# Two-layer hybrid backbone on eight cores: the first loads and the set-up work in another order

## The chip, the cores and the metric

The kernel is one program for one Trainium2 chip and runs on all 8 of its NeuronCores, each with other data. Nothing is exchanged between cores. Its time is the device time of the slowest core, in microseconds (us). Each core has TensorE (PE in the profile), VectorE (DVE), ScalarE (ACT), GpSimd (POOL) and SyncE (SP), and 16 DMA engines. Two of the engines issue DMAs here: SP (the profile's queue q1, hardware_dynamic) and POOL (q0, software_dynamic).

## What is computed

Two trunk layers over 32 context sequences of 256 tokens and 4 latent sequences of 1024. A core has 1536 tokens of 1024 features. Both layers begin in the same way:

```python
m = silu(cond) @ w_mod + b_mod            # modulation: shift, scale, gate (3 x 1024)
h = ln(x) * (1 + scale) + shift
```

Layer 0 then takes `proj = h @ w_in` and cuts it into u, z_a, q, k, v and z_b. Rotary embedding turns q and k, which go into a differential attention. u goes into a bidirectional diagonal state-space model with 64 groups:

```python
dt = exp(log_dt);  mag = exp(lr * dt)
ar, ai = mag * cos(li * dt), mag * sin(li * dt)
fr, fi = ((ar - 1) * lr + ai * li) / den, (ai * lr - (ar - 1) * li) / den
bbr, bbi = fr * br - fi * bi, fr * bi + fi * br
# linear recurrence over time with (ar, ai), input matrix bbr/bbi, output matrix c_re/c_im
```

Layer 1 is a Fourier token mixing. Each layer ends in `LN(alpha * x + gate * out)`. The gate rows of the modulation are used only there.

## The kernel before, in words

The order of work is written out by hand: five functions (`pe_program`, `act_program`, `dve_program`, `pool_program`, `sp_program`) hold the instructions of one engine each, and an engine runs its list in order. `q.wait_ge(label)` holds an engine until the work with that label is done. A DMA with a wait ahead of it holds every later DMA of the same queue.

The stages that matter here, all before or in layer 0's first stage:

- **Loads.** SP loads `cond`, the identity, `log_dt` (LDT), four tiles of tokens `xin` (128 tokens x 1024, 512 KB each; there are four buffers, so tile tt waits until tile tt-4 is normalised), then the state-space tables lam_re (LR), lam_im (LI), the four lq/lk rows (`lq`), then `pswap` (psw, the swap matrix of the rotary step), `h0`, `keep`, `subg`, `bglu`, `bfno`, `Dcol`, the six bias rows `bmod`, the tokens 4 to 11, and the tables b and c. POOL loads the rotary tables and then weights of 128 x 4096 into a ring of five slots `wr`, in order; a slot is loaded again when the matmuls that read it are done.
- **`ln_in`** (DVE and ACT): statistics of 12 token tiles on DVE (`stats`, L1071 and L1073), `scale_shift` (L1076, L1078), and on ACT the square root (L733) and the normalised tile `xn` (L737).
- **`prep_small`** (DVE): all powers of the state matrix, 64 columns wide, from LR, LI, dt and `lq`; ACT does its exponentials and sines in `prep_tables` and copies the powers in `prep_powers`. The end of `prep_small` scales the table B (4 + 2 operations of 128 x 1024); its scratch tiles lie in the `xin` buffers.
- **Modulation rows**: `mod_row(0, n)` on PE, 8 matmuls each, n = 0 to 3 shift and scale, n = 4 and 5 gate; `mod_v` adds the bias on DVE, `mod_col` (PE) and `mod_c` (DVE) turn rows 0 to 3 into columns.
- **`ln(0)`** (PE, transposes) with `ln_out` (ACT, DVE) gives the modulated, transposed tokens `hT`.
- **`first_stage`**: eight rounds gq. In each, PE computes six blocks of q or k (`qk`, L316) with the rotary step (`rope` on DVE, `rot` on PE), builds the state-space operators for 8 groups (`p_ops`, `q_ops`, `m_ev` on DVE, `w_t`, `m_op` on PE), and then, in rounds 0 to 3, the projection u (`u_proj`, L351 and L353).

Of the kernel before, what the change touches and what calls it, by code (L numbers as in the profile page):

```python
# [248 lines left out]
def pe_program(q, e, K):  # L249
# [44 lines left out]
    turn = [0]

    def bank3(*lab):

        b = turn[0] % 3
        turn[0] += 1
        K.table[("bank",) + lab] = b  # L300
        take(b)
        return b

# [763 lines left out]
def dve_program(q, e, K):  # L1067
# [558 lines left out]
def sp_program(q, e, K, dma):  # L1626
# [116 lines left out]
    for nm, t in (("psw", K.pswf), ("h0", K.h0), ("keep", K.keep), ("subg", K.subg), ("bglu", K.bglu), ("bfno", K.bfno), ("Dcol", K.Dcol)):  # L1743
        src = dr[{"psw": "pswap", "Dcol": "ssm_d"}.get(nm, nm)]
        e.dma_start(out=t[:], in_=src).then_inc(*dma.up(nm, nm))
    for n in range(6):
# [312 lines left out]
```

## Time and profile before

| | us |
|---|---|
| runs of the kernel before | 2352.75, 2399.51, 2414.37 (median 2399.51) |
| profiled execution, its own time | 2350.14 |
| its span, slowest core (core 5) | 2348.6 |
| spans of the 8 cores | 2331.2 to 2348.6 |
| granted TensorE clock, mean of a core | 0.775 to 0.781 |
| busy: PE / DVE / ACT / POOL | 1572.9 / 1272.1 / 816.1 / 84.0 |

The span is from the first to the last instruction of the core; 1.5 us lie around it. Busy times of engines overlap, so they don't add up to the span. Windows and starts are in us from the start of the span, on core 5.

### The profile page before, as it was taken

The page shows a single profiled execution, that of the slowest core. Times are in us where ns is not written, and L with a number is a line of the kernel's source. Part 1 is how long each engine was busy: PE and PEld are TensorE (multiplying, and loading weights), DVE is VectorE, ACT ScalarE, POOL GpSimd, SP SyncE. Part 2 cuts the span into 40 slices and gives each one's busy share as a digit, 9 for nine tenths or more (in the row PEclk, how much of TensorE's full clock was granted, in tenths as well). Part 3 has the DMA queues.
Part 4 walks back from the last instruction along what each step waited for, and adds up shares of the span by engine and source line. Part 5 has one row for each costly group of instructions (what it writes and reads, how often), then busy time and mean ns, then how long its engine had stood idle before and what let it go on. Part 6 is the DMA issues. An engine that isn't in the chain of part 4 may idle for free.

```text
span 2348.6 us, 26820 instructions; the slowest of 8 cores (2331.2 to 2348.6 us)
## 1 busy us (share of the span) xinstructions
PE 1572.9 (67%) x8264; PEld 796.1 (34%) x8264; DVE 1272.1 (54%) x2446; ACT 816.1 (35%) x1596; POOL 84.0 (4%) x126
## 2 busy tenths in 40 slices
PE   1127787859506500756666676659479999999976
PEld 0023443324204200423344343334134444444433
DVE  0266547558777876367767767757721110111158
ACT  1252322233107100547666666652243332111111
POOL 0000000003000000100000000000000000000000
PEclk9659888879758855875555555569789999999988
DMA  8901323449303100653112222112610000122253
GB/s 145 215 1 49 91 60 93 126 128 182 104 0 92 47 0 4 151 112 79 30 29 46 47 42 48 30 50 97 148 47 19 19 19 18 30 44 45 45 134 135
DMA packets 81019, 164.36 MB, mean 70 GB/s; under 512 B 37296, under 2 KB 43056, under 8 KB 74224
## 3 DMA queue, kind: packets, MB, share of 16 engines
q0 software_dynamic: 23568, 61.95, 16.4%
q1 hardware_dynamic: 57312, 100.71, 13.5%
q8 instruction: 70, 1.15, 0.2%
q14 instruction: 69, 0.57, 0.1%
HBM read 169.63 MB, written 51.79 MB: 94 GB/s over the span
## 4 chain that ended last, share of the span: by engine, by line
PE 40%; DVE 35%; issue 11%; DMA 6%; ACT 5%; SPq 2%; DVEq 1%; POOL 0%; ACTq 0%; POOLq 0%
PE m_ps L679 7%; DVE m_q L1314 4%; DVE m_zz L1312 4%; DVE m_X L1316 4%; DVE m_X L1376 4%; PE m_ps L606 4%; PE m_ps L672 4%; PE m_ps L526 3%; DVE m_X L1113 3%; PE m_ps L510 3%; DMA m_X<-xin 3%; DVE m_nmx L1362 2%; PE m_ps L638 2%; PE m_ps L639 2%; DVE m_stats L1071 2%
## 5 line engine op out<-in xcount | busy, mean ns | idle before, releaser
L725 ACT ACTIVATE m_Y<-m_ps 128x640 bf16<-128x640 bf16 (+4 forms) x304 | 190.0, 654 | 382.2 <-PE m_ps L526 139.7
L1362 DVE TENSOR_REDUCE m_nmx<-m_ps 128x1 f32<-128x1280 f32 (+1 forms) x192 | 216.4, 1132 | 94.3 <-PE m_ps L510 57.5
L919 ACT ACTIVATE m_X<-m_ps,m_nmx 128x1280 bf16<-128x1280 f32 (+1 forms) x192 | 199.7, 1040 | 17.0 <-DVE m_nmx L1362 16.2
L725 ACT ACTIVATE m_X<-m_ps 128x128 f32<-128x128 f32 (+4 forms) x264 | 115.1, 462 | 219.0 <-PE m_ps L639 93.1
L510 PE MATMUL m_ps<-m_X 68*128 68x512 bf16 (+1 forms) x384 | 155.1, 539 | 41.3 <-ACT m_X L919 38.5
L526 PE MATMUL m_ps<-m_identb,m_X 128*128 128x128 bf16 x704 | 86.8, 297 | 130.8 <-DVE m_X L1376 116.0
L679 PE MATMUL m_ps<-m_X,m_wr 128*128 128x512 bf16 x768 | 173.6, 379 | 0.0
L1476 DVE SCALAR_TENSOR_TENSOR m_Y<-m_ps,m_bfno,m_X 128x512 bf16<-128x512 f32 x48 | 36.0, 751 | 245.9 <-PE m_ps L679 245.9
L476 PE MATMUL m_ps<-m_identf,m_X 128*96 128x128 f32 x8 | 2.8, 428 | 230.1 <-DVE m_X L1316 229.5
L1468 DVE CAST m_U<-m_ps 128x512 bf16<-128x512 f32 x48 | 33.1, 692 | 192.9 <-PE m_ps L617 192.9
L526 PEld LDWEIGHTS m_ps<-m_identb,m_X 128*128 128x128 bf16 x704 | 65.5, 133 | 176.1 <-issue 175.9
L1376 DVE SCALAR_TENSOR_TENSOR m_X<-m_X,m_cmb 128x1280 bf16<-128x1280 bf16 (+1 forms) x96 | 114.8, 1196 | 10.3 <-DVE m_cmb L1372 0.5
L1314 DVE TENSOR_TENSOR m_q<-m_a,m_zz 128x128 f32<-128x128 f32 (+1 forms) x256 | 98.9, 386 | 27.0 <-DVE m_zz L1312 0.8
L679 PEld LDWEIGHTS m_ps<-m_X,m_wr 128*128 128x128 bf16 x768 | 75.2, 98 | 90.6
L316 PE MATMUL m_ps<-m_H,m_wr 128*128 128x512 bf16 x384 | 102.3, 423 | 1.8 <-ACT m_H L745 1.6
L1013 ACT ACTIVATE m_X<-m_ps 128x512 f32<-128x512 f32 x48 | 28.7, 597 | 214.1 <-PE m_ps L672 214.1
L1312 DVE TENSOR_TENSOR m_zz<-m_X 128x64 f32<-128x64 f32 (+1 forms) x256 | 85.5, 334 | 29.3 <-ACT m_Y L725 2.2
L1316 DVE TENSOR_TENSOR m_X<-m_q 128x64 f32<-128x64 f32 (+1 forms) x256 | 85.3, 333 | 26.8
L542 PE MATMUL m_ps<-m_X,m_Y 128*128 128x128 bf16 x704 | 93.7, 308 | 7.9 <-ACT m_Y L725 6.5
L1113 DVE TENSOR_TENSOR m_Y<-m_ps,m_Y 128x512 bf16<-128x512 f32 x64 | 40.3, 683 | 105.9 <-PE m_ps L316 105.8
L638 PE MATMUL m_ps<-m_Y,m_U 128*128 128x512 bf16 x256 | 97.0, 379 | 0.2 <-ACT m_X L725 0.2
L639 PE MATMUL m_ps<-m_Y,m_U 128*128 128x512 bf16 x256 | 97.0, 379 | 0.0
(184 smaller groups left out, 2731.4 us busy)
## 6 DMA issues: line engine op xcount, KB each, us to landing
m_X<-xin SPq DMA_DIRECT2D x24, 512.0 KB, 8.3
m_wr<-wmod POOLq DMA_DIRECT2D x12, 1024.0 KB, 22.2
m_wr<-win_e POOLq DMA_DIRECT2D x12, 1024.0 KB, 12.3
m_wr<-win_o POOLq DMA_DIRECT2D x8, 1024.0 KB, 17.0
m_wr<-wfno POOLq DMA_DIRECT2D x8, 1024.0 KB, 9.9
nk<-m_X SPq DMA_DIRECT2D x24, 256.0 KB, 2.1
nv<-m_Y SPq DMA_DIRECT2D x24, 256.0 KB, 2.9
zs<-m_Y SPq DMA_DIRECT2D x16, 384.0 KB, 2.5
```

The costliest lines, as they stand in the source:

```text
L510: mm = e.matmul(K.bank(3 * m, 3)[:, c0:c0 + n], lhsT=Qt[0:68, qs], rhs=Kt[0:68, c0:c0 + n], start=True, stop=True)
L526: mm = e.transpose(K.bankb(b)[:, k * 128:(k + 1) * 128], K.Pm[i % 2][0][:, kb * 128:(kb + 1) * 128], K.identb[:])
L638: e.matmul(K.bank(b), lhsT=ucs[:, tl, cc], rhs=K.CL[:, tl, ks], start=(tl == 0), stop=False)
L639: mm = e.matmul(K.bank(b), lhsT=ucs[:, tl, ss], rhs=K.SL[:, tl, ks], start=False, stop=(tl == 7))
L679: mm = e.matmul(K.bank(b), lhsT=wf[:, kt, (ot % 2) * 128:(ot % 2 + 1) * 128], rhs=K.mixedT[:, kt, ts], start=(kt == 0), stop=(kt == 15))
L725: e.activation(out=out, in_=in_, func=AF.Copy, scale=scale).then_inc(*q.up(*label))
L919: e.activation(out=K.Pm[i % 2][m][:, 0:n], in_=K.bank(3 * m, 3)[:, 0:n], func=AF.Exp, bias=K.nmx[:, c:c + 1], scale=1.0, accum_out=K.Z[:, ...
L1312: e.tensor_tensor(out=zz, in0=K.Xp[:, :, :, ls, k], in1=K.Xp[:, :, :, ls, k + 1], op=ALU.add).then_inc(*q.up())
L1314: e.tensor_tensor(out=K.q12[:, :, :, :, 0:nl], in0=K.a8[:, :, :, :, 0:nl], in1=zz2, op=ALU.mult).then_inc(*q.up())
L1316: e.tensor_tensor(out=K.Xp[:, :, :, ls, k + 1], in0=K.q12[:, 0, :, :, 0:nl], in1=K.q12[:, 1, ::-1, :, 0:nl], op=ALU.add).then_inc(*q.up())
L1362: e.reduce_max(out=K.nmx[:, c:c + 1], in_=K.bank(3 * m, 3)[:, 0:256 if kind else 1280], axis=AX.X, negate=True).then_inc(*q.up("nm", i, m))
L1376: e.scalar_tensor_tensor(out=P0, in0=P1, scalar=K.cmb[:, c:c + 1], in1=P0, op0=ALU.mult, op1=ALU.add).then_inc(*q.up("A", i))
```

## The change

Seven things are done:

1. SP's list: LDT, LR, LI and the four `lq` rows come directly behind `cond`, ahead of the identity and the tokens 0 to 3; b follows the tokens 0 to 3; `pswap` and the small tables come behind the tokens 4 to 11.
2. DVE does `prep_small` first, then the identity cast, then `ln_in`. ACT does `prep_tables` and `prep_powers` ahead of its `ln_in`. A scratch tile of `prep_small` moves from the `xin` buffers to `zz`, which takes away a wait.
3. The scaling of B is a function of its own, `prep_b`, behind `ln_in`; behind it comes round 0's `p_ops`, and then the modulation.
4. Only rows 0 to 3 of the modulation are computed at the start. The gate rows 4 and 5 are computed in rounds 2 and 3 of the first stage, in a bank of the rotation `bank3`, behind `m_op`.
5. POOL's list: modulation weights 0 to 3, wq 0, rotary tables, wu 0, wq 1, wu 1, gate weights 4 and 5, and then wk 0 as before.
6. The gate rows go to memory (`gate_row`) in rounds 2 and 3, and ACT no longer waits for them in `w_ev`.
7. The tile of bias row 5 lies elsewhere.

The core of the diff:

```diff
@@ pe_program
             w_t(gq)
             m_op(gq)
+            if gq in (2, 3):
+                mod_row(0, gq + 2)
@@
-    for n in range(6):
+    for n in range(4):
         mod_row(0, n, n)
@@ act_program
-        else:
-            q.wait_ge("gw", 0, 4)
-            q.wait_ge("gw", 0, 5)
@@
-    q.wait_ge("bglu")
-    ln_in()
     prep_tables()
     prep_powers()
+    ln_in()
+    q.wait_ge("bglu")
     ln_out(0)
@@ dve_program
-        lprod = K.T[0][:, 0:128].rearrange("q (a n) -> q a n", a=2)
-        q.wait_ge("xn", 0, 11)
+        lprod = K.zz[:].rearrange("q r g l -> q (r g l)")[:, 0:128].rearrange("q (a n) -> q a n", a=2)
@@
+    def prep_b():
+        S = K.sm
+        q.wait_ge("xn", 0, 11)
         q.wait_own()
         q.wait_ge("BR")
         q.wait_ge("BI")
@@
         for gq in range(8):
-            p_ops(gq)
+            if gq:
+                p_ops(gq)
@@
                 m_ev(gq - 1)
+            if gq in (2, 3):
+                mod_v(0, gq + 2)
@@
+    prep_small()
     q.wait_ge("ident")
     e.tensor_copy(out=K.identb[:], in_=K.identf[:]).then_inc(*q.up("identb"))
+    ln_in()
     q.wait_ge("psw")
...
-    ln_in()
-    prep_small()
-    for n in range(6):
+    prep_b()
+    p_ops(0)
+    for n in range(4):
         mod_v(0, n)
@@ pool_program
+    for n in range(4):
+        load(("wmod", 0, n), dr["wmod"][0, n], 8, 512, ("mod", 0, n))
+    load(("wq", 0), dr["win_e"][4], 8, 512, ("qk", "q", 3, 2))
     e.dma_start(out=K.ropeC, in_=dr["ropeC"]).then_inc(*dma.up("ropeC", "ropeC"))
     e.dma_start(out=K.ropeS, in_=dr["ropeS"]).then_inc(*dma.up("ropeS", "ropeS"))
-    for n in range(6):
+    load(("wu", 0), dr["win_e"][0], 8, 512, ("um", 0, 7, 1))
+    load(("wq", 1), dr["win_e"][5], 8, 512, ("qk", "q", 7, 2))
+    load(("wu", 1), dr["win_e"][1], 8, 512, ("um", 1, 7, 1))
+    for n in (4, 5):
         load(("wmod", 0, n), dr["wmod"][0, n], 8, 512, ("mod", 0, n))
```

**SP's queue at the start.** First the kernel before:

```order
L1734 DMA m_cc<-cond 128x16
L1735 DMA m_identf<-ident 128x128
L1736 DMA m_X<-log_dt 128x64
L1738 DMA m_X<-xin 128x1024 x4
L1739 DMA m_X<-lam_re 128x64
L1740 DMA m_X<-lam_im 128x64
L1742 DMA m_lq<-lq 128x64
L1742 DMA m_lq<-lk 128x64
L1742 DMA m_lq<-lq 128x64
L1742 DMA m_lq<-lk 128x64
L1745 DMA m_pswf<-pswap 128x128
```

And the same place with the change:

```order
L1747 DMA m_X<-log_dt 128x64
L1748 DMA m_X<-lam_re 128x64
L1749 DMA m_X<-lam_im 128x64
L1751 DMA m_lq<-lq 128x64
L1751 DMA m_lq<-lk 128x64
L1751 DMA m_lq<-lq 128x64
L1751 DMA m_lq<-lk 128x64
L1752 DMA m_identf<-ident 128x128
L1754 DMA m_X<-xin 128x1024 x4
L1756 DMA m_Y<-b_re 128x1024
L1756 DMA m_Y<-b_im 128x1024
L1675 DMA m_Y<-bmod 2x512 x4
```

The six small tables stood behind the four token tiles and now stand ahead of them; `pswap` now comes behind all twelve.

**POOL's queue at the start** (`wmod` are modulation weights, `win_e` the others). Before:

```order
L1556 DMA m_Y<-ropeC 128x1024
L1557 DMA m_Y<-ropeS 128x1024
L1543 DMA m_wr<-wmod 128x4096 x5
L1543 DMA m_wr<-wmod 128x4096 [waits pe_done]
L1543 DMA m_wr<-win_e 128x4096 [waits pe_done] x11
```

With the change:

```order
L1552 DMA m_wr<-wmod 128x4096 x4
L1552 DMA m_wr<-win_e 128x4096
L1568 DMA m_Y<-ropeC 128x1024
L1569 DMA m_Y<-ropeS 128x1024
L1552 DMA m_wr<-win_e 128x4096 [waits pe_done] x3
L1552 DMA m_wr<-wmod 128x4096 [waits pe_done] x2
```

Five weights still start without a wait; the fifth is now wq 0, and the rotary tables stand behind them.

**DVE's list between the last token tile and the modulation.** Before, the last `scale_shift` and the begin of `prep_small`:

```order
L1076 RECIPROCAL m_rstd<-m_rstd 128x1
L1078 SCALAR_TENSOR_TENSOR m_nmr<-m_mv,m_rstd 128x1
L1113 TENSOR_TENSOR m_X<-m_X 128x64 x2
L1113 TENSOR_TENSOR m_X<-m_lq 128x64 x2
L1140 TENSOR_SCALAR m_X<-m_X 128x64
L1141 TENSOR_REDUCE m_lsum<-m_X 128x2
```

With the change, the same `scale_shift` and what follows it up to the modulation:

```order
L1077 RECIPROCAL m_rstd<-m_rstd 128x1
L1079 SCALAR_TENSOR_TENSOR m_nmr<-m_mv,m_rstd 128x1
L1491 CAST m_pswb<-m_pswf 128x128
L1493 TENSOR_SCALAR m_subg<-m_subg 128x1
L1114 TENSOR_TENSOR m_X<-m_Y,m_X 128x1024 x4
L1114 TENSOR_TENSOR m_Y<-m_X 128x1024 x2
L1207 TENSOR_TENSOR m_X<-m_Y 128x1024 x2
L1114 TENSOR_TENSOR m_X<-m_X 128x1024
L1207 TENSOR_TENSOR m_X<-m_Y 128x1024 x2
L1114 TENSOR_TENSOR m_X<-m_X 128x1024
L1085 TENSOR_TENSOR m_Y<-m_ps,m_Y 2x512 x4
```

The narrow operations of `prep_small` have gone ahead of the statistics; the cast of `pswap`, B and round 0's `p_ops` now stand between the statistics and the modulation.

## Rows read from the trace of the kernel before

**Rows 1.** The page: the chain that ended last, share of the span by engine

```profile
PE 40%; DVE 35%; issue 11%; DMA 6%; ACT 5%; SPq 2%; DVEq 1%; POOL 0%; ACTq 0%; POOLq 0%
```

**Rows 2.** Windows of the set-up: busy time by engine, clock, DMA share

```profile
core 5: us, PE busy (x) PEld busy (x) DVE busy (x) ACT busy (x) POOL busy (x), PEclk, DMA share, GB/s
0.00:50.00 50.00, 0.00 (x0) 0.00 (x0) 0.40 (x1) 3.04 (x4) 4.17 (x12) 1.00 0.91 163
68.00:116.00 48.00, 0.00 (x0) 0.00 (x0) 14.36 (x44) 12.48 (x17) 0.53 (x1) 0.54 0.99 222
```

**Rows 3.** Waits in 0 to 180 us: in total, times, longest

```profile
PE m_ps L271 <- DVE m_Y L1084: 88.8, 1, 88.8
DVE m_pswb L1482 <- DMA m_pswf<-pswap: 46.5, 1, 46.5
```

**Rows 4.** DVE in order of time: start, us, line and operation, idle before

```profile
53.06 1.29 DVE L1071 BATCH_NORM_STATS2 m_stats<-m_X 128x6 f32<-128x512 f32 x2 [0.26 <-DMA m_bfno<-bfno]
...
71.42 1.29 DVE L1071 BATCH_NORM_STATS2 m_stats<-m_X 128x6 f32<-128x512 f32 x2 [10.85 <-DMA m_X<-xin]
...
116.29 0.36 DVE L1113 TENSOR_TENSOR m_X<-m_lq 128x64 f32<-128x64 f32 x2 [1.65 <-ACT m_X L737]
...
145.86 1.34 DVE L1113 TENSOR_TENSOR m_X<-m_X 128x64 f32<-128x64 f32 x5 [0.24 <-DVE m_X L1113]
148.09 4.63 DVE L1113 TENSOR_TENSOR m_X<-m_Y,m_X 128x1024 f32<-128x1024 f32 x4 [0.88 <-ACT m_Y L725]
...
155.42 3.67 DVE L1084 TENSOR_TENSOR m_Y<-m_ps,m_Y 2x512 f32<-2x512 f32 x6 [0.24 <-DVE m_Y L1113]
```

**Rows 5.** PE in order of time, set-up and round 0

```profile
52.59 11.56 PE L263 MATMUL m_ps<-m_wr,m_sc 128*2 128x512 bf16 x40 [52.59 <-DVE m_pswb L1482]
...
173.87 5.30 PE L316 MATMUL m_ps<-m_H,m_wr 128*128 128x512 bf16 x16 [1.57 <-ACT m_H L745]
181.88 0.38 PE L307 MATMUL m_ps<-m_Y,m_identb 128*128 128x512 bf16 x1 [2.71 <-DVE m_Y L1113]
```

**Rows 6.** DMAs issued in 0 to 56 us: count, KB each, median us to landing

```profile
m_wr<-wmod POOLq DMA_DIRECT2D x5, 1024.0 KB, 32.0
m_lq<-lk SPq DMA_DIRECT2D x2, 32.0 KB, 42.1
m_X<-lam_re SPq DMA_DIRECT2D x1, 32.0 KB, 36.8
m_X<-lam_im SPq DMA_DIRECT2D x1, 32.0 KB, 42.2
```

**Rows 7.** When SP issued some of them: start, us of issue

```profile
5.72 0.67 SPq L1739 DMA_DIRECT2D m_X<-lam_re  x1
6.44 0.58 SPq L1740 DMA_DIRECT2D m_X<-lam_im  x1
...
58.20 0.36 SPq L1750 DMA_DIRECT2D m_X<-xin  x1
```

**Rows 8.** DMA packets of 36.2 to 42 us: packets, MB, share

```profile
q0 software_dynamic: 127, 0.91, 93.8%
q1 hardware_dynamic: 127, 0.03, 3.9%
```

**Rows 9.** A token tile's load in 1600 to 1660 us: to landing

```profile
m_X<-xin SPq DMA_DIRECT2D x7, 512.0 KB, 4.3
```

**Rows 10.** ACT around the token tiles

```profile
73.43 1.24 ACT L737 ACTIVATE m_X<-m_X,m_nmr,m_rstd 128x1024 bf16<-128x1024 f32 x1
...
113.82 2.37 ACT L737 ACTIVATE m_X<-m_X,m_nmr,m_rstd 128x1024 bf16<-128x1024 f32 x2 [0.17 <-DVE m_nmr L1078]
```

**Rows 11.** DVE in rounds 0 and 2 of the first stage

```profile
173.06 2.36 DVE L1203 TENSOR_TENSOR m_X<-m_Y 128x1024 f32<-128x1024 f32 x2
...
180.46 2.47 DVE L1113 TENSOR_TENSOR m_Y<-m_ps,m_Y 128x512 bf16<-128x512 f32 x4
...
306.62 1.29 DVE L1113 TENSOR_TENSOR m_Y<-m_ps,m_Y 128x512 bf16<-128x512 f32 x2 [14.50 <-PE m_ps L316]
```

More of the change, by code:

```diff
@@ L192, in __init__ @@
         self.fm = [Y[:, 24576 + i * 1536:26112 + i * 1536] for i in range(2)]
-        self.mrow0 = [Y[0:2, 12288 + i * 1024:13312 + i * 1024].bitcast(F32) for i in range(6)]
+        self.mrow0 = [Y[0:2, c:c + 1024].bitcast(F32) for c in (12288, 13312, 14336, 15360, 16384, 27648)]
         self.mrow1 = [Y[0:2, 17408 + i * 1024:18432 + i * 1024].bitcast(F32) for i in range(2)]
@@ L255, in take, with bank3, mod_row @@
                 q.wait_ge(*lab)
-    def mod_row(l, n, b):
+    turn = [0]
+    def bank3(*lab):
+        b = turn[0] % 3
+        turn[0] += 1
+        K.table[("bank",) + lab] = b
+        take(b)
+        return b
+    def mod_row(l, n, b=None):
+        if b is None:
+            b = bank3("mod", l, n)
         wv = K.wview(("wmod", l, n), 8, 512)
@@ L292, in ln @@
             q.wait_ge("hTB", l, kt)
[L294 to L302, printed above, removed]
     def rot(r):
@@ L1082, in mod_v @@
         q.wait_ge("bmod", l, n)
-        b = n if l == 0 else 7
+        b = 7 if l else n if n < 4 else K.bk("mod", 0, n)
         e.tensor_tensor(out=K.mrow(l, n), in0=K.bank(b)[0:2], in1=K.mrow(l, n), op=ALU.add).then_inc(*q.up("modv", l, n))
@@ L1555, in pool_program @@
     e.memset(K.mhalf[:], -0.5).then_inc(*q.up("mhalf"))
+    for n in range(4):
+        load(("wmod", 0, n), dr["wmod"][0, n], 8, 512, ("mod", 0, n))
+    load(("wq", 0), dr["win_e"][4], 8, 512, ("qk", "q", 3, 2))
     e.dma_start(out=K.ropeC, in_=dr["ropeC"]).then_inc(*dma.up("ropeC", "ropeC"))
     e.dma_start(out=K.ropeS, in_=dr["ropeS"]).then_inc(*dma.up("ropeS", "ropeS"))
-    for n in range(6):
+    load(("wu", 0), dr["win_e"][0], 8, 512, ("um", 0, 7, 1))
+    load(("wq", 1), dr["win_e"][5], 8, 512, ("qk", "q", 7, 2))
+    load(("wu", 1), dr["win_e"][1], 8, 512, ("um", 1, 7, 1))
+    for n in (4, 5):
         load(("wmod", 0, n), dr["wmod"][0, n], 8, 512, ("mod", 0, n))
-    for n in range(2):
-        load(("wq", n), dr["win_e"][4 + n], 8, 512, ("qk", "q", 4 * n + 3, 2))
-        load(("wu", n), dr["win_e"][n], 8, 512, ("um", n, 7, 1))
     for n in range(2):
@@ L1734, in sp_program @@
     e.dma_start(out=K.cc[:], in_=dr["cond"]).then_inc(*dma.up("cc", "cc"))
-    e.dma_start(out=K.identf[:], in_=dr["ident"]).then_inc(*dma.up("ident", "ident"))
     e.dma_start(out=K.LDT, in_=dr["log_dt"]).then_inc(*dma.up("LDT", "LDT"))
-    for tt in range(4):
-        e.dma_start(out=K.xin[tt], in_=dr["xin"][tt * 128:(tt + 1) * 128, :]).then_inc(*dma.up(f"xin{tt}", "xin", tt))
     e.dma_start(out=K.LR, in_=dr["lam_re"]).then_inc(*dma.up("LR", "LR"))
@@ L1742, in sp_program @@
         e.dma_start(out=K.lq[:, i, :], in_=dr[nm].partition_broadcast(128)).then_inc(*dma.up("lq", "lq"))
[L1743 to L1746, printed above, removed]
+    e.dma_start(out=K.identf[:], in_=dr["ident"]).then_inc(*dma.up("ident", "ident"))
+    for tt in range(4):
+        e.dma_start(out=K.xin[tt], in_=dr["xin"][tt * 128:(tt + 1) * 128, :]).then_inc(*dma.up(f"xin{tt}", "xin", tt))
+    for nm, t in (("BR", K.B[0]), ("BI", K.B[1])):
+        e.dma_start(out=t, in_=dr[{"BR": "b_re", "BI": "b_im"}[nm]]).then_inc(*dma.up(nm, nm))
+    for n in range(4):
         bmod(0, n)
@@ L1750, in sp_program @@
         e.dma_start(out=K.xin[tt % 4], in_=dr["xin"][tt * 128:(tt + 1) * 128, :]).then_inc(*dma.up(f"xin{tt % 4}", "xin", tt))
-    for nm, t in (("BR", K.B[0]), ("BI", K.B[1]), ("CR", K.Cc[0]), ("CI", K.Cc[1])):
-        src = dr[{"BR": "b_re", "BI": "b_im", "CR": "c_re", "CI": "c_im"}[nm]]
-        e.dma_start(out=t, in_=src).then_inc(*dma.up(nm, nm))
+    for nm, t in (("psw", K.pswf), ("h0", K.h0), ("keep", K.keep), ("subg", K.subg), ("bglu", K.bglu), ("bfno", K.bfno), ("Dcol", K.Dcol)):
+        src = dr[{"psw": "pswap", "Dcol": "ssm_d"}.get(nm, nm)]
+        e.dma_start(out=t[:], in_=src).then_inc(*dma.up(nm, nm))
+    for nm, t in (("CR", K.Cc[0]), ("CI", K.Cc[1])):
+        e.dma_start(out=t, in_=dr[{"CR": "c_re", "CI": "c_im"}[nm]]).then_inc(*dma.up(nm, nm))
     e.dma_start(out=K.maskF[:], in_=dr["maskF"]).then_inc(*dma.up("mask"))
     e.dma_start(out=K.maskB[:], in_=dr["maskB"]).then_inc(*dma.up("mask", "mask"))
-    gate_row(0, 4)
-    gate_row(0, 5)
+    bmod(0, 4)
+    bmod(0, 5)
     def tok_out(kind, n2, tt):
@@ L1779, in sp_program @@
             s_m(gq - 1)
+        if gq in (2, 3):
+            gate_row(0, gq + 2)
         if gq >= 4:
```

## The prediction

> **What bounds the kernel now.** I looked first at how the span divides [rows 1]: PE carries 40% of the chain, DVE 35%, and the rest is waiting. An edit of the set-up can only move the set-up and the first stage, so I read those alone. The windows [rows 2] say what the first 50 us are: DVE works 0.40 us of them, PE not at all, and the DMA engines are busy for 0.91 of the time. From 68 to 116 us DMA is at 0.99, DVE at 14 of 48 us. The waits [rows 3] name the two long ones: DVE stands 46.5 us for `pswap`, a table of 64 KB, and PE then stands 88.8 us between the modulation rows and the modulation columns. So the path is a line of four pieces, and the first real matmul (qk, L316) is its end, at 173.87 [rows 5]:
> (a) waiting for small tables until 53.06; (b) `ln_in`, 53.06 to 116.2, [rows 4, 10]; (c) `prep_small` with B, 116.29 to 155.4, DVE alone [rows 4]; (d) modulation, transposes, 155.42 to 173.87, which is 18.45 us [rows 4, 5].
> (b) waits for transfers with DVE mostly idle; (c) is 39 us of DVE work that needs no token. The change lays (c)'s first part over the waiting in (a) and takes weights out of (b).
>
> **When the tables land.** This is the term on which most hangs, because `prep_small` now starts the DVE list. LR was issued at 5.72 and took 36.8 us, so it landed at 42.5; LI, issued at 6.44, landed 42.2 us later, at 48.6 [rows 6, 7]. Each is 32 KB, and they are 6.1 us apart. The packet count shows why [rows 8]: between 36.2 and 42 us the two queues put through exactly 127 packets each, POOL's weights taking 93.8% of the engines' time and SP's table 3.9%. While weights are queued, a packet of SP's goes through per packet of POOL's; a DMA over 128 rows therefore costs as much as a weight's turn, however small it is. I take 6.3 us for a turn (the 6.1 us above and a little for the start of the stream).
> In the new order POOL has five weights and then two rotary tables; the stream can begin at about 3 us. SP has LDT (mostly ahead of the stream), LR, LI and four lq rows: six turns. Five turns of 6.3 us end at 34.5, the sixth is over beside the rotary tables, 2 to 3 us later. Tables complete at **37 us** (bounds: 10 us if small tables slip through in one or two turns, 51 us if they stay as late as the lk rows, 42.1 us on the way [rows 6] and just ahead of `pswap`, whose wait ended 1 us before 53.06 [rows 3, 4]). I take 37 because the rows on LR and LI are the same situation: small table, weights queued.
>
> **The Trainium skill on this queue.** The page "DMA: Bandwidth & Descriptors", section "Queues, rings and completion order", says that an engine goes round the queues but drains a whole packet, typically 9 to 17 descriptors, before it turns to the next. By that rule an engine's 8 rows of LR, and of LI, could pass in one turn; that is the rival "tables slip through" below. The trace speaks against it as a saving here: the counts on both queues are equal, and LR took a full turn.
>
> **prep_small.** From the first operation on lq at 116.29 to the end of the narrow operations (145.86 + 1.34) it took 30.9 us [rows 4]. It has the same operations; I take off 0.3 us since ACT's first exponentials are done before. It ends at 37 + 30.6 = 67.6; identity cast 0.4 us; `ln_in` starts at **T0 = 68**. ACT ends its copies of the powers 0.9 us after DVE (the wait ahead of 148.09, rows 4), inside DVE's first statistics. Tokens 0 to 3 land in 37 to 46 us, when no weight is queued any more: hidden.
>
> **ln_in.** Before, it took 53.06 to 116.19 (113.82 + 2.37), 63.1 us [rows 4, 10]. The tokens 4 to 11 wait for buffers. Before, tile 4 was issued at 58.20 [rows 7], 5.1 us after the start, and its statistics began at 71.42 [rows 4], so 13 us per load, with five weights queued beside it. Now no weight is queued, since POOL's next load waits for modulation row 0. An undisturbed load took 4.3 us [rows 9]. The loop is load 4.3, statistics of that tile, shift and `xn` of the tile before (71.42 to 73.43 + 1.24 = 3.3 us, rows 4 and 10), issue 0.2: 7.8 us for three tiles. Issues of 4, 5, 6 at T0 + 5.1, 7.0, 8.9; then 7 and 10 at 13 and 20.8, 8 and 11 at 15 and 22.8. Tile 11 lands at T0 + 27.1, and the last `xn` is 4.6 us after that (statistics 1.5, two shifts, two `xn` of 2.37 together [rows 4, 10]): **T0 + 31.7**, against 63.1. Bounds: 28 (DVE-bound, 12 x 1.9 + 5) and 50 us.
> `pswap` and the six small tables behind it are now issued after tile 11. They are short and nothing contends, so I put them at T0 + 28.5, and `ln_in` holds DVE until T0 + 29.7: hidden by 1 us. If they come later, PE's rows shift with them; see next.
>
> **B, p_ops, modulation.** B takes 7.1 us (148.09 to 155.2) and p_ops(0) 7.4 us (173.06 to 180.46) [rows 4, 11]: DVE reaches `mod_v` at T0 + 31.7 + 14.6 = T0 + 46.3. On PE 40 matmuls took 11.56 us, 2.3 us a row [rows 5], so four rows run from T0 + 30 to T0 + 39.3: hidden by 7 us of DVE work. p_ops(0) is thus on the path here; it is given back in part below. Then (d), unchanged, 18.45 us: the two `mod_v` fewer cost nothing, as PE's columns set that pace. First qk at T0 + 64.9 = **132.9**, against 173.87: 41.0 us earlier.
>
> **First stage.** Before, PE waited 2.71 us in round 0 at 181.88 for the rotary step behind p_ops(0) [rows 5]. DVE now gets there before the matmul: 2.5 us gained. Rounds 2 and 3 get a modulation row each on PE, 2.3 us, where PE sets the pace (DVE idles 14.50 us before 306.62, rows 11): 4.6 us lost. `mod_v` makes DVE wait until that row is done, with p_ops(gq+1) queued behind it; some 7 us late against 14.5 us of slack: nothing. The gate weight 5 has its slot when q 3 is done, some 90 us ahead of use; wu 0, wq 1, wu 1 are asked for at T0 + 32 to 39 and first used at T0 + 90. SP's `gate_row` waits for `mod_v` ahead of the next round's stores, which wait for later work anyway: nothing.
>
> **Sum.** 41.0 + 2.5 - 4.6 = 38.9 us. Span 2348.6 - 38.9 = 2309.7; with the 1.5 us around it **2311 us**, 1.7% less than the profiled execution's 2350.14. The median of the runs shown, 2399.51, lies 49 us above that execution, so a median after may lie as much above 2311. I forecast the time on the scale of the profiled execution. Below 2%, 47 us, is about what a measurement of this kernel can't tell from no change.
>
> **Rivals.**
> *Tables slip through.* If several small tables pass in a turn, they are complete by 10 to 20 us; then T0 is 41 to 51 and 17 to 27 us more are gained: 2284 to 2294. For it: small packets take next to no engine time [rows 8]. Against: LR, LI. This is the only way past 2%, apart from a sum that is off by 8 us. Chance 0.17.
> *Tables stay late, the change doesn't do what it says.* Were something ahead of them, so that they come at 51 us, T0 is 82: 2325. With `ln_in` slow as well (50 us, since all eight cores load tokens at once) 2343. Chance 0.20.
> *Slower, by the clock.* After the set-up PE holds 40% of the chain [rows 1], 940 us, paced by the granted clock, 0.775 on this core. A PE sequence that begins elsewhere, with rows added between bursts, may be granted less. It decides from 39 / 940 = 4.1%, a mean below 0.743, where the 8 cores lie between 0.775 and 0.781; at 0.72 the kernel would take 2311 + 940 x 0.076 = 2382. Chance 0.03.
> *The forecast*: 0.60, of which a tenth beyond 47 us.
>
> **Range and chances.** Low 2284, tables at 10 us. High 2372: the late case, 2325, with the 47 us by which a median may lie above. Faster by over 2%: 0.17 + 0.06 + 0.01 = 0.24. Slower by over 2%: 0.02. Within: 0.74.
>
> **What would show it.** Right: LR and LI land about 6 us apart, the lq rows near 37, no long gap in DVE from 37 to 98; token loads 4 to 11 land in 4 to 5 us; modulation rows near 98 to 107, done before DVE's `mod_v` near 114; first L316 near 133; two more groups of 8 matmuls in rounds 2 and 3. Wrong: `mod_v` waiting for PE (then `pswap` is late and each us counts), statistics waiting over 3 us a tile, or PE waiting for a weight slot in the first stage.

## The result, and the profile after

| | before | after |
|---|---|---|
| median of the runs, us | 2376.13 | 2320.68 |
| fastest to slowest of four | 2347.01 to 2414.37 | 2317.9 to 2409.06 |
| profiled execution, its own time | 2350.14 | 2317.9 |
| span of its slowest core | 2348.6 (core 5) | 2316.4 (core 4) |
| granted clock of the cores | 0.775 to 0.781 | 0.787 to 0.793 |

The ratio is **0.9869, 95% interval 0.9842 to 0.9897**: 1.3% faster, which stays within the 2% that is hard to tell from no change. The ratio is taken over undisturbed runs, and 2399.51 and 2414.37 of the kernel before and 2409.06 of the changed one aren't among them. The whole of it lies ahead of the first qk. Over the eight cores the median start of the first qk went from 175.0 to 141.0 us, 34.0 earlier; the median span went from 2343.1 to 2312.6, 30.5 shorter.

The windows of the set-up (columns as in [rows 2]) show the new order: waiting, `prep_small`, `ln_in`, then B, `p_ops` and modulation.

```profile
core 4: us, PE busy (x) PEld busy (x) DVE busy (x) ACT busy (x) POOL busy (x), PEclk, DMA share, GB/s
0.00:48.00 48.00, 0.00 (x0) 0.00 (x0) 0.64 (x4) 3.44 (x6) 4.17 (x12) 1.00 0.88 132
48.00:78.00 30.00, 0.00 (x0) 0.00 (x0) 22.50 (x132) 21.52 (x67) 0.00 (x0) 1.00 0.26 98
78.00:110.00 32.00, 1.12 (x3) 0.37 (x4) 20.88 (x64) 19.02 (x27) 0.00 (x0) 1.00 0.58 174
110.00:144.00 34.00, 24.57 (x159) 18.08 (x159) 21.56 (x28) 9.27 (x8) 2.12 (x4) 0.75 0.76 124
```

DVE did 0.40 us of work in the first 50 us before [rows 2], and 0.64 us in the first 48 now: the wait wasn't filled, another one took its place. The list of waits says which (compare [rows 3], where it was `pswap` with 46.5 us):

```profile
PE m_ps L275 <- ACT m_X L741: 108.9, 1, 108.9
DVE m_zz L1114 <- DMA m_lq<-lk: 26.3, 1, 26.3
DVE m_X L1114 <- DMA m_X<-lam_im: 21.0, 1, 21.0
```

DVE in order of time, which answers to [rows 4]:

```profile
21.03 0.36 DVE L1114 TENSOR_TENSOR m_X<-m_X 128x64 f32<-128x64 f32 x2 [21.03 <-DMA m_X<-lam_im]
...
47.73 0.36 DVE L1114 TENSOR_TENSOR m_zz<-m_lq 128x64 f32<-128x64 f32 x2 [26.34 <-DMA m_lq<-lk]
...
78.09 1.28 DVE L1072 BATCH_NORM_STATS2 m_stats<-m_X 128x6 f32<-128x512 f32 x2
...
86.89 1.29 DVE L1072 BATCH_NORM_STATS2 m_stats<-m_X 128x6 f32<-128x512 f32 x2 [1.31 <-DMA m_X<-xin]
...
108.29 0.23 DVE L1491 CAST m_pswb<-m_pswf 128x128 bf16<-128x128 f32 x1
...
110.26 4.63 DVE L1114 TENSOR_TENSOR m_X<-m_Y,m_X 128x1024 f32<-128x1024 f32 x4 [1.68 <-ACT m_X L741]
...
124.87 2.46 DVE L1085 TENSOR_TENSOR m_Y<-m_ps,m_Y 2x512 f32<-2x512 f32 x4
```

`prep_small` does two small operations at 21.03, then stands until the last `lq` row is there, at 47.73, and with the identity cast it takes 30.4 us from there. `ln_in` starts at 78.09 and takes 31.9 us, where it took 63.1 [rows 4, 10]; the first tile that comes through a reused buffer keeps the statistics waiting for 1.31 us, not 10.85 [rows 4]. The cast of `pswap` stands at 108.29 with no wait ahead of it. B and `p_ops` reach `mod_v` 14.6 us after 110.26.

The loads answer to [rows 6, 7]: first those issued in 0 to 60 us, then those in 83 to 106 us.

```profile
m_wr<-wmod POOLq DMA_DIRECT2D x4, 1024.0 KB, 21.6
m_lq<-lk SPq DMA_DIRECT2D x2, 32.0 KB, 38.0
m_X<-lam_im SPq DMA_DIRECT2D x1, 32.0 KB, 18.5
...
m_X<-xin SPq DMA_DIRECT2D x8, 512.0 KB, 4.4
m_pswf<-pswap SPq DMA_DIRECT2D x1, 64.0 KB, 4.9
```

The packets of 6 to 43 us answer to [rows 8]:

```profile
q0 software_dynamic: 764, 5.17, 91.7%
q1 hardware_dynamic: 762, 0.17, 3.4%
```

764 packets on one queue and 762 on the other: the two again went packet for packet. SP moved 0.17 MB in the time in which POOL moved 5.17 MB.

PE in order of time answers to [rows 5]:

```profile
108.88 9.92 PE L275 MATMUL m_ps<-m_wr,m_sc 128*2 128x512 bf16 x32 [108.88 <-ACT m_X L741]
...
125.68 6.95 PE L283 MATMUL m_ps<-m_identf,m_Y 2*128 2x2 f32 x32 [6.88 <-DVE m_Y L1085]
...
143.93 3.40 PE L318 MATMUL m_ps<-m_H,m_wr 128*128 128x512 bf16 x15 [1.79 <-ACT m_H L749]
...
253.91 3.57 PE L275 MATMUL m_ps<-m_wr,m_sc 128*2 128x512 bf16 x8
...
298.67 3.57 PE L275 MATMUL m_ps<-m_wr,m_sc 128*2 128x512 bf16 x8
```

The four rows are done at 118.8, some 6 us before `mod_v` at 124.87. PE then stands 6.88 us for the operators on DVE, where it stood 88.8 us before [rows 3]. The two gate rows are the last two lines, in rounds 2 and 3.

### The profile page after: what moved, and what is told of

Read it like the earlier page. It is cut to its first block, busy times and chain, and to the rows that moved or that the text cites. A ratio compares the mean times of both kernels' runs of the same rounds, so it can differ in the third digit from the quotient of the medians.

```text
span 2316.4 us, 26704 instructions; the slowest of 8 cores (2302.3 to 2316.4 us)
## 1 busy us (share of the span) xinstructions
PE 1564.1 (68%) x8158; PEld 795.4 (34%) x8264; DVE 1272.5 (55%) x2446; ACT 815.9 (35%) x1596; POOL 84.0 (4%) x126
## 3 DMA queue, kind: packets, MB, share of 16 engines
q1 hardware_dynamic: 57312, 100.71, 13.6%
## 4 chain that ended last, share of the span: by engine, by line
PE 42%; DVE 35%; issue 11%; DMA 6%; ACT 5%; DVEq 1%; SPq 0%; POOL 0%; ACTq 0%; POOLq 0%
PE m_ps L683 7%; DVE m_q L1321 4%; DVE m_zz L1319 4%; DVE m_X L1323 4%; DVE m_X L1383 4%; PE m_ps L610 4%; PE m_ps L676 4%; PE m_ps L530 3%; DVE m_X L1114 3%; PE m_ps L514 3%; DVE m_nmx L1369 3%; PE m_ps L643 2%; PE m_ps L642 2%; DVE m_stats L1072 2%; PE m_ps L621 2%
## 5 line engine op out<-in xcount | busy, mean ns | idle before, releaser
L275 PE MATMUL m_ps<-m_wr,m_sc 128*2 128x512 bf16 x96 | 31.3, 491 | 108.9 <-ACT m_X L741 108.9
L318 PE MATMUL m_ps<-m_H,m_wr 128*128 128x512 bf16 x370 | 100.5, 422 | 3.9 <-ACT m_H L749 1.8
L643 PE MATMUL m_ps<-m_Y,m_U 128*128 128x512 bf16 x256 | 97.1, 379 | 0.7
L595 PE MATMUL m_ps<-m_wr,m_Y 128*128 128x512 bf16 x376 | 86.5, 391 | 12.6 <-DMA m_wr<-wout_o 11.0
```

The costliest lines, as they stand in the source:

```text
L318: mm = e.matmul(K.bank(b), lhsT=wv[:, kt, (h % 4) * 128:(h % 4 + 1) * 128], rhs=K.hT[:, kt, tb * 512:(tb + 1) * 512], start=(kt == 0), sto ...
L643: mm = e.matmul(K.bank(b), lhsT=ucs[:, tl, ss], rhs=K.SL[:, tl, ks], start=False, stop=(tl == 7))
```

## The experiments

All compute the whole reference. Unless said otherwise, the diffs are against the changed kernel. "First qk" is the median over the eight cores of the time at which the first L316 (L318) begins, and "span" the median of their spans. The changed kernel has 141.0 and 2312.6.

| kernel | ratio to before, 95% | last lq row | `ln_in` starts | first qk | span |
|---|---|---|---|---|---|
| before | | 51.6 | 53.2 | 175.0 | 2343.1 |
| after | 0.9869 (0.9842 to 0.9897) | 45.2 | 75.6 | 141.0 | 2312.6 |
| e1_lq_late | 0.9760 (0.9743 to 0.9778) | 54.2 | 50.4 | 116.3 | 2286.7 |
| e2_w_after_tab | 0.9762 (0.9744 to 0.9779) | 12.2 | 42.7 | 112.8 | 2284.2 |
| e3_b_hold | 0.9878 (0.9857 to 0.9899) | 51.0 | 52.4 | 143.0 | 2310.2 |
| e4_tab_late | not taken | 52.6 | 83.0 | 148.4 | 2323.8 |
| e5_pops_back | 0.9858 (0.9839 to 0.9877) | 44.2 | 74.7 | 130.3 | 2305.7 |
| e6_gate_first | 0.9854 (0.9836 to 0.9872) | 44.7 | 75.2 | 139.3 | 2307.3 |
| e7_two_w | not taken | 25.0 | 55.5 | 120.1 | 2293.5 |
| e8_all | 0.9719 (0.9693 to 0.9744) | 57.1 | 36.1 | 109.7 | 2275.2 |
| e9_best | 0.9692 (0.9679 to 0.9706) | 72.6 | 36.4 | 99.8 | 2273.3 |
| e10_lam_later | 0.9664 (0.9650 to 0.9678) | 72.3 | 36.4 | 92.7 | 2266.3 |

From the first qk to the end (median span less median first qk) all of them need 2165.5 to 2175.4 us. So a step is judged by the first qk; a few us at the end can't be assigned. "First stage" below is the time from the start of the first qk matmul to the end of the last, again the median of the cores: 307.1 us before and 308.9 after.

**e1_lq_late: take the lq rows off the path.** Their DMAs go behind the tokens 0 to 3 and b, and the two things that need them, which no power of the state matrix uses, go out of `prep_small`:

```diff
@@ sp_program
     for nm, t in (("BR", K.B[0]), ("BI", K.B[1])):
         e.dma_start(out=t, in_=dr[{"BR": "b_re", "BI": "b_im"}[nm]]).then_inc(*dma.up(nm, nm))
+    for i, nm in enumerate(("lq1", "lk1", "lq2", "lk2")):
+        e.dma_start(out=K.lq[:, i, :], in_=dr[nm].partition_broadcast(128)).then_inc(*dma.up("lq", "lq"))
@@ dve_program
     e.tensor_copy(out=K.pswb[:], in_=K.pswf[:]).then_inc(*q.up("pswb"))
+    lam_sum()
...
     prep_b()
+    lam_out()
```

> Theory (turns): each small DMA of SP over 128 rows pays one turn of POOL's weight stream, 6.5 to 7.4 us, so the four lq rows held prep_small from 21 us (LI) to 45 to 48 us. With them behind the tokens, DVE's table work starts at LI, near 21 us, and ln_in near 51 instead of 75 to 78; first qk near 116 (median of the cores was 141.0), span 22 to 26 us shorter than the changed kernel, about 2290. Rival (broadcast): the lq rows are late because reading one row into 128 partitions is slow in itself, and LR and LI pay no turn: then the same gain here, but tokens 0 to 3 land as before near 50 to 55. Rival (clock or order elsewhere): first qk earlier, but the span moves less than half of it.

**e2_w_after_tab: take the weights away from the tables.** One wait ahead of POOL's first load:

```diff
+    q.wait_ge("lq")
     for n in range(4):
         load(("wmod", 0, n), dr["wmod"][0, n], 8, 512, ("mod", 0, n))
```

> POOL's first weight waits for the four lq rows; nothing else differs from the changed kernel. Theory (turns): without a weight stream all six tables land by 8 to 11 us; ln_in can start near 41; the stream now runs beside the tokens 0 to 3, 8.2 us a tile, so tile 3 lands near 50 and costs ln_in about 4 us; first qk near 110, span 28 to 34 us shorter than the changed kernel. Rival (broadcast slow in itself): the lq rows still take 20 us or more, ln_in starts near 60 or later. Rival (the stream is the bound): the weights start 8 us later and are waited for by PE, modulation row 3 or the first qk waits on its weight, and the gain is under 15 us.

The first qk came at 116.3 and 112.8, against 141.0. DVE's wait for the last table is the line to read; e1 and then e2:

```profile
21.17 0.36 DVE L1114 TENSOR_TENSOR m_X<-m_X 128x64 f32<-128x64 f32 x2 [21.17 <-DMA m_X<-lam_im]
```

```profile
6.29 0.36 DVE L1114 TENSOR_TENSOR m_X<-m_X 128x64 f32<-128x64 f32 x2 [6.29 <-ACT m_X L1019]
...
13.13 0.36 DVE L1114 TENSOR_TENSOR m_zz<-m_lq 128x64 f32<-128x64 f32 x2 [6.49 <-DMA m_lq<-lk]
```

In e1 LI is the last table for which DVE stands; the long wait for lq is gone. In e2 LI is there before ACT's exponential is done, and the wait for lq is 6.49 us instead of 26.34. Two quite different edits that each end the lq wait give 25 and 28 us: the landing of the lq rows held the path, and what held them was the weights. The rival of e1, that reading one row into 128 partitions is slow in itself and LR and LI pay no turn, would have let the tokens 0 to 3 land as before. By the median of the cores they landed from 34.5 to 48.5 us in e1 and from 48.6 to 53.5 in the changed kernel, while LR and LI stayed at 13.6 and 20.6. e2's forecast was a little too early: 8 to 11 us for the tables and 110 for the first qk, against 12.2 and 112.8.

**e7_two_w: how much each weight costs the tables.** Two weights start at once, the others wait:

```diff
     for n in range(4):
+        if n == 2:
+            q.wait_ge("lq")
         load(("wmod", 0, n), dr["wmod"][0, n], 8, 512, ("mod", 0, n))
```

> The changed kernel with POOL's third weight (and all behind it) waiting for the last lq row, so that only two weights are queued beside the tables. Theory (turns): LR and LI pay a turn each and land as in the changed kernel (near 14 and 21); the lq rows find no stream and follow within 3 to 5 us, 24 to 26 us, against 12.2 with none queued and 45.2 with five: the landing goes with the number of weights. ln_in starts 30.4 us after it, near 55; first qk near 120. Rival (a fixed cost of the lq rows): they land more than 10 us after LI.

The last lq row landed at 12.2 us with no weight queued (e2), at 25.0 with two, at 45.2 with five. That is some 6.5 us per weight, a turn of the queue for each. Times to landing of the small tables, e2 and then e7:

```profile
m_lq<-lk SPq DMA_DIRECT2D x2, 32.0 KB, 6.9
m_X<-lam_im SPq DMA_DIRECT2D x1, 32.0 KB, 3.1
```

```profile
m_lq<-lk SPq DMA_DIRECT2D x2, 32.0 KB, 18.2
m_X<-lam_im SPq DMA_DIRECT2D x1, 32.0 KB, 16.8
```

**e3_b_hold: only take the weights away from the tokens.** This is the kernel before with one wait in POOL's list, so that the weights that follow the first five don't load beside the tokens 4 to 11:

```diff
     for n in range(6):
+        if n == 5:
+            q.wait_ge("xn", 0, 11)
         load(("wmod", 0, n), dr["wmod"][0, n], 8, 512, ("mod", 0, n))
```

> The kernel before with one wait added: POOL's sixth weight and all behind it wait until token tile 11 is normalised. DVE's and SP's order are those of before. Theory (most of the gain is that no weight is loaded beside the tokens 4 to 11): ln_in shrinks from 63 to about 32 us, as in the changed kernel, first qk from 175.0 (median of the cores) to about 144, span 28 to 31 us shorter than before, so nearly the whole gain of the change from one wait. Rival (the gain is the table work laid over the first 50 us): ln_in stays above 50 us, first qk moves under 12 us, or the weights come late for the modulation rows and qk.

```profile
52.10 1.29 DVE L1071 BATCH_NORM_STATS2 m_stats<-m_X 128x6 f32<-128x512 f32 x2 [0.22 <-DMA m_bfno<-bfno]
...
60.88 1.29 DVE L1071 BATCH_NORM_STATS2 m_stats<-m_X 128x6 f32<-128x512 f32 x2 [1.27 <-DMA m_X<-xin]
...
85.75 0.36 DVE L1113 TENSOR_TENSOR m_X<-m_lq 128x64 f32<-128x64 f32 x2 [1.66 <-ACT m_X L737]
```

The tables come as late as before (DVE starts at 52.10, in [rows 4] at 53.06), but the token loop ends 33.6 us after it, not 63.1. The ratio, 0.9878, is that of the whole change, 0.9869: with `prep_small` where it was, one wait gives as much. The changed kernel has this gain without a wait of its own, since its `pswap` stands behind the tokens, PE's rows wait for it, and so no slot of the weights' ring comes free during `ln_in`: POOL's next weight is issued at 113.00.

**e4_tab_late: the change with the tables where they were**, behind the tokens 0 to 3:

```diff
     e.dma_start(out=K.LDT, in_=dr["log_dt"]).then_inc(*dma.up("LDT", "LDT"))
+    e.dma_start(out=K.identf[:], in_=dr["ident"]).then_inc(*dma.up("ident", "ident"))
+    for tt in range(4):
+        e.dma_start(out=K.xin[tt], in_=dr["xin"][tt * 128:(tt + 1) * 128, :]).then_inc(*dma.up(f"xin{tt}", "xin", tt))
     e.dma_start(out=K.LR, in_=dr["lam_re"]).then_inc(*dma.up("LR", "LR"))
```

> The changed kernel with SP's small tables behind the identity and the tokens 0 to 3, as before the change; DVE's order stays that of the change. Theory (turns): LR lands near 42 to 46, the last lq row at 50 to 53, 5 to 8 us later than in the changed kernel (45.2, median of the cores), as the stream ends near 45 to 49 anyway; first qk 5 to 8 us later than 141.0. So moving the tables ahead bought little and moving DVE's work much. Rival (tables first is what counts): first qk 20 us or more later.

The lq rows landed at 52.6 instead of 45.2, `ln_in` began 7.4 us later, and so did the first qk, 148.4. So "tables first" by itself is worth 7 us at the first qk, where e2, which takes the whole lq wait away, gives 28.

**e5_pops_back: round 0's `p_ops` back behind the modulation.**

```diff
         for gq in range(8):
-            if gq:
-                p_ops(gq)
+            p_ops(gq)
...
     prep_b()
-    p_ops(0)
```

> The changed kernel with round 0's p_ops back behind the modulation. Theory (my working): the 7.4 us of DVE leave the path ahead of mod_v, but PE's modulation rows (done 6.9 us before mod_v in the changed kernel) then are next late, so first qk comes 6.5 to 7.4 us earlier (near 134), and round 0 gets 2.5 to 3.5 us longer as before the change; net 3 to 5 us shorter. Rival: p_ops(0) is free where it stands, since the rows on PE would be waited for anyway; then first qk stays at 141 and the first stage gets 3 us longer.

```profile
106.98 9.93 PE L275 MATMUL m_ps<-m_wr,m_sc 128*2 128x512 bf16 x32 [106.98 <-ACT m_X L741]
116.84 4.47 PE L283 MATMUL m_ps<-m_identf,m_Y 2*128 2x2 f32 x32
```

The first qk came 10.7 us earlier, at 130.3, where 6.5 to 7.4 had been expected. It is more than the 7.4 us of `p_ops`, because the columns of the modulation (L283) took 4.47 us instead of 6.95, and `ln_in` had begun 0.9 us earlier (7.4 + 2.5 + 0.9 = 10.8). The columns do the same work in both; what differs is the granted clock. The windows of the columns (as in [rows 2]), in the change and then in e5:

```profile
125.68:132.63 6.95, 6.95 (x33) 6.93 (x34) 2.15 (x6) 0.00 (x0) 0.00 (x0) 0.50 1.02 150
```

```profile
116.84:121.31 4.47, 4.47 (x34) 4.45 (x34) 1.75 (x6) 0.00 (x0) 0.53 (x1) 0.81 1.02 167
```

In the change the columns begin 16.8 us after PE's first matmul and run wholly at the lower level, 0.50 (1.2 GHz); in e5 they begin 9.9 us after it, and the 0.81 says that for more than half of that time the 2.4 GHz level was still granted. The first stage took 310.5 instead of 308.9 us. The median span fell by 6.9 us, yet the ratio, 0.9858, lies within the interval of the change: a gain in the kernel's time isn't shown.

**e6_gate_first: the gate rows back at the start.** All six rows there, their weights ahead of wq 0, and `gate_row` back too:

```diff
-            if gq in (2, 3):
-                mod_row(0, gq + 2)
...
-    for n in range(4):
+    for n in range(6):
         mod_row(0, n, n)
```

> The changed kernel with all six modulation rows at the start, the gate weights ahead of wq 0 in POOL's queue, and no row in rounds 2 and 3. Theory: rows 4 and 5 run on PE beside p_ops(0) and cost at most 2 us before mod_v (the sixth weight, asked for when row 0 is done, takes 9 to 10 us); the first stage gets 6 to 7 us shorter, since a row in rounds 2 and 3 took 3.57 us of PE at the lower clock level; net 4 to 6 us shorter than the changed kernel. Rival: the first qk then waits for wq 0, which is no longer loaded early; it lands about 25 us after mod row 1, near 137 to 140, so first qk moves 0 to 3 us later.

```profile
106.68 10.21 PE L275 MATMUL m_ps<-m_wr,m_sc 128*2 128x512 bf16 x40 [106.68 <-ACT m_X L739]
121.44 3.57 PE L275 MATMUL m_ps<-m_wr,m_sc 128*2 128x512 bf16 x8 [4.55 <-DMA m_wr<-wmod]
124.94 6.98 PE L283 MATMUL m_ps<-m_identf,m_Y 2*128 2x2 f32 x32
```

PE waited 4.55 us for the sixth weight, which needs a slot; even so the first qk came 1.7 us earlier than in the change. The first stage took 305.1 us instead of 308.9, 3.8 less, where 6 to 7 had been expected. Moving the gate rows gained nothing at the start and cost 3.8 us in the stage; neither shows in the ratio.

**e8_all: e1, e5 and e6 together**, and POOL's first load behind LI, so that `prep_small` starts early:

```diff
+    q.wait_ge("LI")
-    for n in range(4):
+    for n in range(5):
         load(("wmod", 0, n), dr["wmod"][0, n], 8, 512, ("mod", 0, n))
```

> All together: lq rows behind the tokens, POOL's weights wait for LI only, p_ops(0) back in round 0, all six modulation rows at the start. Theory: LI lands near 6, ln_in starts near 37, tiles 4 to 6 are loaded beside the weight stream and cost it 5 to 8 us, first qk near 97 to 103; first stage 304 to 307 us. Span 42 to 46 us below the changed kernel, 2266 to 2272. Rival (the stream then bounds): the stream is stretched by the tokens and by waiting, PE's rows or wq 0 are late, and it ends no better than the two single edits, 2284.

```profile
59.55 1.29 DVE L1070 BATCH_NORM_STATS2 m_stats<-m_X 128x6 f32<-128x512 f32 x2 [15.83 <-DMA m_X<-xin]
```

`ln_in` began at 36.1 us, but then stood 15.83 us for the fifth token tile: the lq rows and the small loads, each a turn behind the weights, stood ahead of it in SP's queue. A wait removed at the start had come back one stage later; the first qk came at 109.7, not at 97 to 103 as expected.

**e9_best: clear the queues for the tokens.** Against e8, the lq rows go behind tile 11, wq 0 and the rotary tables wait for it, and the gate rows go back to rounds 2 and 3:

```diff
+    q.wait_ge("xn", 0, 11)
+    load(("wq", 0), dr["win_e"][4], 8, 512, ("qk", "q", 3, 2))
     e.dma_start(out=K.ropeC, in_=dr["ropeC"]).then_inc(*dma.up("ropeC", "ropeC"))
```

> Built from what e1, e2, e5 and e8 showed. POOL's first four weights wait for LI; wq 0 and the rotary tables wait until tile 11 is normalised; the lq rows come behind the small tables that follow tile 11; p_ops(0) is back in round 0; four modulation rows at the start, two in rounds 2 and 3. Theory (turns): LI lands near 6, ln_in starts near 36; four weights end near 44, so that only tile 4 shares its way with a weight and DVE's 15.8 us wait for tile 4 in e8 shrinks to under 4 us; ln_in takes 32 to 35 us; first qk 55.6 us after ln_in's start plus 1 to 3, near 93 (e8: 109.7); rest as in e5. Span near 2265, ratio to the kernel before 0.966 to 0.970. Rival: the set-up is then bound by something else (the modulation weights for PE, B, or wq 0, which is asked for near 69), first qk over 103 and no gain over e8.

```profile
45.83 1.29 DVE L1072 BATCH_NORM_STATS2 m_stats<-m_X 128x6 f32<-128x512 f32 x2 [1.95 <-DMA m_X<-xin]
...
72.43 0.36 DVE L1114 TENSOR_TENSOR m_zz<-m_lq 128x64 f32<-128x64 f32 x2 [5.69 <-DMA m_lq<-lk]
73.55 4.63 DVE L1114 TENSOR_TENSOR m_X<-m_Y,m_X 128x1024 f32<-128x1024 f32 x4 [0.28 <-DVE m_subg L1498]
```

The 15.83 us are 1.95. What is late next is the lq rows themselves, 5.69 us, with B queued behind their use on DVE. PE's columns stood behind DVE again and took 6.96 us, at a granted clock of 0.50. The first qk came at 99.8, where 93 had been expected; e10, without the two, comes to 92.7.

**e10_lam_later: the use of the lq rows behind B.** Against e9:

```diff
     e.tensor_copy(out=K.pswb[:], in_=K.pswf[:]).then_inc(*q.up("pswb"))
-    lam_sum()
...
     prep_b()
-    lam_out()
+    lam_sum()
     for n in range(4):
         mod_v(0, n)
+    lam_out()
```

> e9 with one step moved: DVE's sum over the lq rows stands behind B, not behind the pswap cast, and its last operation behind the modulation rows. In e9 the rows landed near 72.6 while tile 11 was normalised near 68, so DVE stood about 4 us for them ahead of B. Theory (a small table's landing decides only through what is queued behind its wait): the wait goes, mod_v comes 4 to 5 us earlier, where PE's rows (done 5.7 us before mod_v in e9) are just ready; first qk near 95 to 96 (e9: 99.8), span 3 to 5 us shorter, near 2269. Rival: PE's modulation rows or the first weight wq 0 (landed at 84 in e9) take the place, first qk within 1 us of e9.

```profile
68.33 4.63 DVE L1114 TENSOR_TENSOR m_X<-m_Y,m_X 128x1024 f32<-128x1024 f32 x4 [2.03 <-ACT m_X L741]
75.59 0.36 DVE L1114 TENSOR_TENSOR m_zz<-m_lq 128x64 f32<-128x64 f32 x2 [0.17 <-DVE m_Y L1114]
```

```profile
66.59 8.69 PE L275 MATMUL m_ps<-m_wr,m_sc 128*2 128x512 bf16 x32 [66.59 <-DVE m_subg L1497]
...
77.08 4.46 PE L283 MATMUL m_ps<-m_identf,m_Y 2*128 2x2 f32 x32 [1.80 <-DVE m_Y L1085]
```

The first qk came at 92.7, 7.1 us earlier than in e9, where 4 to 5 had been expected. B begins 5.2 us earlier, and the columns take 4.46 us instead of 6.96, as part of them now runs at the higher clock (0.84 over them). The ratio is 0.9664: 3.4% faster than the kernel before, and some 2% faster than the change (0.9664 / 0.9869 = 0.979).

## Why the prediction was right and wrong

**The failed step is "When the tables land".** The change went the way that was forecast, and 2320.68 lies in the range. But 37 us was forecast for the last table, and the last lq row landed at 47.6 us on the slowest core, 45.2 by the median. The mechanism held: one packet of SP's per packet of POOL's, 764 against 762, and the landing follows the number of weights (12.2, 25.0, 45.2 us with none, two and five). The size was off, in three terms. (Landing times here are of single DMAs on core 4, the issue plus the time to landing.) The first weight landed at 13.64 us, 12.1 us after its issue, where 3 + 6.3 = 9.3 had been assumed: 4.3 us. The four further weights landed 7.4 us apart ((43.29 - 13.64) / 4), not 6.3: 4.4 us. The sixth turn, beside the rotary tables, ended 4.3 us behind the last weight (43.29 to 47.63), not 2.5: 1.8 us; how much of that is the rotary table's and how much the row's own time isn't separated. Together 10.6 us, and the first qk on the slowest core came 11.0 us later than forecast (143.93 against 132.9). The 6.1 us between LR and LI [rows 6, 7] was one gap in a stream. In the same trace of the kernel before the five weights landed at 19.23, 27.45, 35.85, 42.05 and 48.49, 7.3 us apart on average: that would have been the better row, and it was there to be read. The sign that was named for a right forecast, no long gap in DVE from 37 us on, was absent: DVE had gaps of 21.03 and 26.34 us and started at 47.73.

**The other steps** up to the first qk held within 0.7 us: `prep_small` with the identity cast 30.4 us (31.0 forecast), `ln_in` 31.9 (31.7), a token load 4.4 (4.3), B and `p_ops` 14.6 (14.5), the rest to the first qk 19.1 (18.45). `pswap` was hidden as forecast. (By its own terms the forecast's 64.9 us behind T0 are 46.3 + 18.45 = 64.75, a slip of 0.15 us.)

**The rival "tables slip through"** is out. The Trainium skill, "DMA: Bandwidth & Descriptors", section "Queues, rings and completion order", has an engine drain a packet of 9 to 17 descriptors before it turns to another queue. Of such a saving this trace shows nothing: equal counts of packets, and LI 6.2 us after LR (20.94 against 14.70), a turn for each. The rival's price was about right, as e2 shows: with the tables at 12.2 us `ln_in` starts at 42.7 (41 to 51 worked out), and the first qk comes at 112.8, 20 us ahead of the forecast's 132.9, where 17 to 27 had been worked out. **"Tables stay late"**, 51 us and 2325 us, came nearer to the median of 2320.68 than the forecast, but by luck: nothing stood ahead of the tables, as it supposes; the turns were longer. **"Slower, by the clock"** is out. The mean clock of a core rose from 0.775 to 0.781 before to 0.787 to 0.793 after, but that is no faster PE: it comes from the set-up, where PE stands until 108.88 with 1.00 granted, and had 0.54 granted in 68 to 116 us before [rows 2]. From the first qk to the end the granted clock is 0.78 on the slowest core in both, and e3 has a mean of 0.778 to 0.782 with the same gain in time.

**The first stage.** Forecast was a net loss of 2.1 us; measured by medians it was 1.8 (307.1 to 308.9). Its terms came less close. Round 0, first qk to `u_proj`, fell from 25.6 to 22.3 us, 3.3 gained (2.5 forecast). The gate rows took 3.57 us each and not 2.3, 7.1 together, at a granted clock of 0.50 in both stretches; taking both out gave back 3.8 us (e6). `mod_v` kept DVE waiting for 7.65 us and nobody else, as forecast.

**`p_ops` on the path** was counted at 7.4 us and cost 10.7 (e5), since it also moves PE's columns behind the fall of the clock, where they take 2.5 us more. The prediction had (d) unchanged at 18.45 us, which held only because those columns ran at 0.50 before as well (6.96 us from 156.25).

**The sum.** Forecast 38.9 us, 1.7%; measured 32.2 on the slowest core and 30.5 by the median, 1.3%. At the first qk it was 34.0 by the median; of the 3.5 us lost behind it 1.8 are in the first stage. The rest lies in stages whose code did not change, about as much as kernels with the same code there differ by; where it went is open. Set beside the median of 2399.51 that stood ahead of it, 2311 promises 3.7%, nearly three times the 1.3% that came. That part of the miss is no mechanism: the forecast was on the scale of the profiled execution, 2350.14, as the prediction says, and there it promises 1.7%.

**What the gain is made of** was not in the prediction. It had `ln_in` 31.4 us shorter as one term of the chain, without seeing that this part alone would do: keeping weights away from the tokens gives 32.0 us at the first qk and 32.9 of span (e3, 2343.1 to 2310.2). With p_ops(0) behind the modulation the whole new order comes to 130.3 (e5), 12.7 us ahead of e3; 7.4 us of such a gain go with "tables first" (e4). p_ops(0) ahead of the modulation then takes 10.7 back (e5), which leaves the changed kernel 2.0 us ahead of e3 at the first qk and level with it in time.

## What to carry to other kernels

Ahead of a small table that work waits for, count the DMAs of the other queue that can start before it: here each cost it 6.5 us, and one wait on the queue of the bulk loads was worth as much as a new order of the whole set-up. Ask of each operand at the head of a list who really needs it: the lq rows served a scalar used much later, and held all of `prep_small`. When a wait goes, look at the same queue one stage on, since the loads that were moved stand somewhere (15.83 us in e8, 5.69 in e9).

## What the runs showed of the hardware

- While both queues had work, an SP packet of 256 bytes went with each POOL packet of 8 KB (764 and 762 packets in 6 to 43 us), so a table of 32 KB landed with a weight of 1 MB: LR at 14.70 and LI at 20.94, the weights at 13.64 and 20.76.
- Four rows of 256 bytes, each read into 128 partitions, took longer than tables of the same 32 KB even with no weight queued: on the slowest core of e2 LR and LI landed at 4.65 and 5.58 us, the four lq rows at 5.75, 8.55, 9.68 and 13.04. In e9 the table ahead of them landed at 65.30 and the last of them at 72.33.
- The 32 small matmuls of the modulation columns take 6.95 to 6.98 us where the granted clock over them is 0.50, the 1.2 GHz level (before, after, e6, e9), and 4.32 to 4.47 us where it is 0.81 to 0.84 (e5, e8, e10), that is, where they begin before the clock falls. A stand of PE directly ahead of them doesn't decide: in e5, e6 and e8 there is none, and they take 4.47, 6.98 and 4.32 us. A modulation row took 1.89 us at the 2.4 GHz level (e8) and 3.57 at the 1.2 GHz level (rounds 2 and 3).
